# Hybrid decoder layer on eight cores: ScalarE stores the update maps, weight lists merged, joins of 32 columns, head sums in 64x64 products

## The edit

ScalarE issues the stores of the update maps right after it has copied them; SyncE keeps the gather, now ahead of the weight load of the same step. The inverted blocks go out in two stores, columns first, and the two expansions wait apart. Only odd blocks are joined, with 32 columns, in place in one buffer. The head sum is two 64x64 products. The attention's and the recurrence's weight items are one list, of which attention's SyncE, ScalarE and VectorE also load and split the recurrence's first two (K and R of pair 0).

```diff
@@ Weights / attention stage @@
+        items, self.attention_at = attention_items(d, m.xh, m.xl)
+        first, self.at = len(items), {}
+        self.EARLY = first + 2
...
-            for n in range(len(items)):
+            for n in range(weights.EARLY):
                 split.load(sp, n)
...
             store_output(DA_HEADS - 1)
+            for n in range(len(at), weights.EARLY):
+                split.hi(act, n)
...
             mix_gate(1, "mu_gate2")
+            for n in range(len(at), weights.EARLY):
+                split.lo(dve, n)
@@ recurrence stage, SyncE @@
             def gather(k):
-                sp.wait_ge(bm_out, k + 1)
-                for h in range(2):
-                    out = bass.AP(tensor=m.maps_out.tensor, offset=(k % 2) * NT * MAP_PITCH + h * HEAD_PITCH,
-                                  ap=[[CHUNK, CHUNK], [MAP_PITCH, NT], [1, CHUNK]])
-                    sp.dma_start(out, bmap[half_of(h), k % 2, :, :, :].rearrange("p c t n -> p (c t) n")
-                                 ).then_inc(packed[k % 2], 16)
                 sp.wait_ge(packed[k % 2], 32 * (k // 2 + 1))
...
             def scatter(k):
-                sp.wait_ge(substituted[k % 2], k // 2 + 1)
-                sp.dma_start(m.blocks_back[k % 2].rearrange("w q n -> q w n"), solved[:, k % 2, :, :]
-                             ).then_inc(unpacked[k % 2], 16)
-                sp.wait_ge(unpacked[k % 2], 16 * (k // 2 + 1))
+                sp.wait_ge(solved_cols[k % 2], k // 2 + 1)
+                sp.dma_start(m.blocks_back[k % 2, 0], solved[:, k % 2, 0, :]).then_inc(cols_stored[k % 2], 16)
+                sp.wait_ge(solved_rows[k % 2], k // 2 + 1)
+                sp.dma_start(m.blocks_back[k % 2, 1], solved[:, k % 2, 1, :]).then_inc(rows_stored[k % 2], 16)
+                sp.wait_ge(cols_stored[k % 2], 16 * (k // 2 + 1))
...
             for n in range(-1, GROUPS - 2, 2):
                 i = (n + 1) // G + 1
+                if maps_in(n) is not None:
+                    gather(maps_in(n))
                 if n % G == G - 1:
...
-                if maps_in(n) is not None:
-                    gather(maps_in(n))
@@ TensorE @@
-                mm(PS[:, CHAIN, :], m.c(C_HSUM), dirn[:, halves(half)], start=True, stop=True).then_inc(ksum_mm, 1)
+                for h in range(2):
+                    last = mm(PS[half_of(h), CHAIN, :], m.c(C_HSUM)[half_of(h), half_of(h)], dirn[half_of(h), halves(half)],
+                              start=True, stop=True)
+                last.then_inc(ksum_mm, 1)
...
             def grow32(n):
...
-                    last = mm(PS[half_of(h), CHAIN + cc, l * CHUNK:(l + 1) * CHUNK], TC32[half_of(cc), h, l, :],
+                    last = mm(PS[half_of(h), CHAIN + cc, l * ODD:(l + 1) * ODD], TC32[half_of(cc), h, l, :],
                               joined[half_of(cc), h, l, :], start=True, stop=True)
@@ ScalarE @@
+            def store_maps(k):
+                act.wait_ge(bm_out, k + 1)
+                if k >= 2:
+                    act.wait_ge(gathered[k % 2], 16 * (k // 2))
+                for h in range(2):
...
+                    act.dma_start(out, bmap[half_of(h), k % 2, :, :, :].rearrange("p c t n -> p (c t) n")
+                                  ).then_inc(packed[k % 2], 16)
...
                     copy_maps(maps, FRONT + 1)
+                    store_maps(maps)
@@ VectorE @@
-                    masked(joined[:, :, :, :], CHAIN, H_LEVEL).then_inc(x_out, 1)
+                    join(0).then_inc(x_out, 1)
...
-                    v.tensor_tensor(TH64[:, :, :, :], quads(both(CHAIN, 0, P)), TH32[:, :, :, :],
+                    at_level = TH[:, n % 2, :, :, ODD:CHUNK]
+                    v.tensor_tensor(at_level, both(CHAIN, 0, 2 * ODD).rearrange("p c (l i) -> p c l i", i=ODD), at_level,
                                     ALU.add).then_inc(t_out, 1)
@@ GpSimd, expand @@
-                pool.wait_ge(scattered[k % 2], 48 * (k // 2 + 1))
+                pool.wait_ge(heads_in[k % 2], 16 * (k // 2 + 1))
                 if n >= 2:
-                    pool.wait_ge(t_out, 2 * (n - 2) + 1)
+                    pool.wait_ge(qw_mm, n - 1)
```

More of the change, by code:

```diff
@@ L99, in shape_constants @@
     tiles += [r == c, r < c, r <= c, r // BLOCK == c // BLOCK]
-    tiles += [((c // s) % 2 == 1) & (r // s == c // s - 1) for s in LEVELS]
+    for s in LEVELS:
+        odd = c[:, (c[0] // s) % 2 == 1]
+        tiles.append(np.tile(r // s == odd // s - 1, 2))
     const = np.concatenate([np.asarray(t, np.float32) for t in tiles], axis=1)
@@ L202, in __init__, with take_raw @@
         self.order = [sum(it[2] is None for it in items[:n]) for n in range(len(items) + 1)]
-    def take_raw(self, ctx, slots):
-        raw = ctx.enter_context(self.nc.sbuf_tensor("raw_" + str(len(self.items)), [P, slots, D], F32))
-        self.raw = [raw[:, j, :] for j in range(slots)]
+    def take_raw(self, ctx, slots, places):
+        raw = ctx.enter_context(self.nc.sbuf_tensor("raw", [P, slots, D], F32))
+        self.raw = [raw[:, j, :] if j < slots else None for j in range(places)]
     def before(self, n):
@@ L259, in product, with attention_items, item, attention_stage @@
     return mm(out, left[1], right[0], start=False, stop=stop, skip_group_check=shared)
-def attention_stage(nc, m, d, lora):
+def attention_items(d, xh, xl):
+    GROUP = 4 * P
+    w_in = tile_rows(d["w_in"][0])
+    items, at = [], {}
+    def item(key, src, shape, targets=None):
+        at[key] = len(items)
+        items.append((src, shape, targets))
+    for half in range(2):
+        hs = slice(half * HALF, (half + 1) * HALF)
+        item(("x", 0, half), d["xT"][:, 0:1, hs], (1, HALF), (xh[:, 0:1, hs], xl[:, 0:1, hs]))
+        if half == 0:
+            item(("V", 0, 0), w_in[:, 0:1, 2 * D:2 * D + GROUP], (1, GROUP))
+    for k in range(1, KT):
+        item(("x", k), d["xT"][:, k:k + 1, :], (1, S), (xh[:, k:k + 1, :], xl[:, k:k + 1, :]))
+        if k == 1:
+            item(("V", 0, "second"), w_in[:, 1:2, 2 * D:2 * D + GROUP], (1, GROUP))
+        elif k % 2 == 0:
+            item(("V", 0, k // 2), w_in[:, k:k + 2, 2 * D:2 * D + GROUP], (2, GROUP))
+    for q in range(KT // 2):
+        item(("V", 1, q), w_in[:, 2 * q:2 * q + 2, 2 * D + GROUP:3 * D], (2, GROUP))
+    for h in range(DA_HEADS):
+        item(("K", h), w_in[:, :, D + h * P:D + (h + 1) * P], (KT, P))
+        for k in range(KT) if h == 0 else ():
+            item(("Q", k), w_in[:, k:k + 1, 0:D], (1, D))
+    item("lora", w_in[:, :, LW0:LG0], (KT, P))
+    item(("gate", 0), w_in[:, :, LG0:LG0 + P], (KT, P))
+    item(("gate", 1), w_in[:, :, GATE0 - P:GATE0], (KT, P))
+    return items, at
+def attention_stage(nc, m, d, lora, weights):
     PS, cols, keep, xh, xl = m.PS, m.cols, m.keep, m.xh, m.xl
@@ L269, in attention_stage @@
         sem = semaphores(nc, ctx, "a_")
[L271 to L297, removed]
+        split, at = weights.split, weights.attention_at
         def ahead(h):
             return [at["K", h]] if h < DA_HEADS else [at["lora"]] if h == DA_HEADS else [at["gate", 0], at["gate", 1]]
-        split = Split(nc, sem, items, [n % 4 for n in range(len(items))], 3)
-        split.take_raw(ctx, 4)
-        split.take_parts(ctx)
+        extra_raw = sb("extra_raw", [P, len(weights.EXTRA), D])
+        for j, slot in enumerate(weights.EXTRA):
+            split.raw[slot] = extra_raw[:, j, :]
         vtok = sb("v_tokens", [P, NT, D])
@@ L841, in recurrence_stage @@
         half_ready, keyed = sem("half_ready"), sem("keyed")
-        packed, gathered, substituted, unpacked, scattered = (
-            [sem(n + str(j)) for j in range(2)] for n in ("packed", "gathered", "substituted", "unpacked", "scattered"))
+        packed, gathered, solved_cols, solved_rows = (
+            [sem(n + str(j)) for j in range(2)] for n in ("packed", "gathered", "solved_columns", "solved_rows"))
+        cols_stored, rows_stored, heads_in, chunks_in = (
+            [sem(n + str(j)) for j in range(2)] for n in ("columns_stored", "rows_stored", "blocks_by_head_in", "blocks_by_chunk_in"))
         pchain = sem("pool_chain")
         own_mm, own_out = sem("own_maps_mm"), sem("own_maps_out")
-        first_ready, x_mm, x_out, t_mm, t_out = (sem(n) for n in ("first_ready", "x_mm", "x_out", "t_mm", "t_out"))
+        first_h, first_c, x_mm, x_out, t_mm, t_out = (
+            sem(n) for n in ("first_by_head", "first_by_chunk", "x_mm", "x_out", "t_mm", "t_out"))
         turn32_mm, turn32_out = sem("turn32_mm"), sem("turn32_out")
@@ L882, in half_of, with odd_blocks @@
             return slice(RW_HD * r, RW_HD * r + RW_HD)
+        def odd_blocks(x):
+            return x.rearrange("p (b two i) -> p b two i", two=2, i=BLOCK)[:, :, 1, :]
         def maps_in(n):
@@ L928, in scatter @@
                 sp.dma_start(diag_h[:, k % 2, :, :, :].rearrange("p c t i -> p (c t) i"), src
-                             ).then_inc(scattered[k % 2], 16)
+                             ).then_inc(heads_in[k % 2], 16)
```

(53 more changed lines are left out.)

40 lines of the change are left out of this document (20 added, 20 removed).

## The program it belongs to

```python
def step(state, inp):                       # RWKV-7, 16 heads of 64
    r_t, w_t, k_t, v_t, a_t, b_t = inp
    sa = einsum('bhvk,bhk->bhv', state, a_t)
    state = state * w_t + sa[..., None] * b_t + v_t[..., None] * k_t
    return state, einsum('bhvk,bhk->bhv', state, r_t)

kk = heads(kf * k_k)
kk = kk / max(sqrt(sum(kk ** 2, axis=-1)), 1e-12)    # head sums
```

## The kernel as it stood

| | |
|---|---|
| median of 3 runs | 1095.72 us (1090.03 to 1158.73) |
| the profiled execution's own time | 1091.84 us |
| its span, slowest core (3) | 1090.2 us |
| span, all cores | 1078.2 to 1090.2 us |
| busy: TensorE, VectorE, ScalarE, GpSimd | 92%, 56%, 46%, 25% |
| TensorE busy, 30 us stretches from 400 to 730 us | 27.90 to 30.00 us |
| TensorE busy, 730-760, 760-790, 790-820 us | 27.06, 27.13, 25.60 us |
| granted clock, 277-286 and 286-292 us | 0.55, 0.53 |
| barrier between attention and recurrence | at 277.2 us |
| GpSimd waiting for scattered blocks, 300-850 us | 121.4 us |

### Profiler output for the unedited kernel

How to read it: one execution, slowest core, us unless ns; L and a number is a source line. 1 busy time by engine, 2 the same in 40 slices (tenths; PEclk the granted TensorE clock), 3 DMA queues, 4 the chain that set the end, 5 groups by cost and what they waited for, 6 DMA issues and landing times. The chain is left out here.

```text
span 1090.2 us, 29713 instructions; the slowest of 8 cores (1078.2 to 1090.2 us)
## 1 busy us (share of the span) xinstructions
PE 1001.9 (92%) x11152; PEld 761.3 (70%) x11152; DVE 606.5 (56%) x980; ACT 503.3 (46%) x793; POOL 267.8 (25%) x686
## 2 busy tenths in 40 slices
PE   7999799999599999999999999998888998779995
PEld 6777567878487677677766777676667776657773
DVE  4221464555263555555564655566675377478886
ACT  4211333443454535354543544454665365557773
POOL 0100100000005455555444545554730000000000
PEclk9999899999799999999999999999999999989998
DMA  8811711000244111222222222213876299769990
GB/s 217 174 39 39 178 40 39 21 20 2 58 124 102 30 31 40 45 40 46 44 46 43 47 44 45 45 41 105 250 250 197 75 279 333 237 165 308 317 339 29
DMA packets 141994, 123.35 MB, mean 113 GB/s; under 512 B 71280, under 2 KB 112000, under 8 KB 141856
## 3 DMA queue, kind: packets, MB, share of 16 engines
q1 hardware_dynamic: 139504, 113.79, 37.6%
q0 software_dynamic: 1920, 6.09, 2.9%
q10 hardware_dynamic: 432, 1.57, 0.4%
HBM read 114.61 MB, written 6.83 MB: 111 GB/s over the span
## 5 line engine op out<-in xcount | busy, mean ns | idle before, releaser
L257 PE MATMUL PS<-x_high,high 128*128 128x512 f32 (+1 forms) x480 | 202.7, 422 | 9.9 <-DVE low L244 8.9
L259 PE MATMUL PS<-x_high,low 128*128 128x512 f32 (+1 forms) x480 | 181.2, 378 | 0.0
L258 PE MATMUL PS<-x_low,high 128*128 128x512 f32 (+1 forms) x480 | 180.6, 376 | 0.0
L244 DVE TENSOR_TENSOR low<-late_raw,high 128x1024 fp32r<-128x1024 f32 (+1 forms) x105 | 125.4, 1205 | 44.9 <-ACT high L238 41.9
L238 ACT CAST high<-late_raw 128x1024 fp32r<-128x1024 f32 (+1 forms) x105 | 107.3, 1033 | 41.5 <-PE PS L259 38.8
L2079 POOL TENSOR_TENSOR substitution_term<-blocks_inverted,blocks 64x15 f32<-64x15 f32 (+7 forms) x240 | 95.2, 397 | 115.5 <-DMA blocks<-maps_out 82.7
L257 PEld LDWEIGHTS PS<-x_high,high 128*128 128x128 f32 x480 | 90.9, 189 | 35.6 <-issue 15.2
L244 DVE TENSOR_TENSOR low<-raw,high 128x1024 fp32r<-128x1024 f32 (+1 forms) x54 | 65.0, 1205 | 87.7 <-ACT high L238 87.5
L259 PEld LDWEIGHTS PS<-x_high,low 128*128 128x128 f32 x480 | 91.1, 190 | 17.5
L258 PEld LDWEIGHTS PS<-x_low,high 128*128 128x128 f32 x480 | 91.6, 191 | 9.1 <-issue 0.5
L2081 POOL TENSOR_TENSOR blocks_inverted<-blocks_inverted,substitution_term 64x15 f32<-64x15 f32 (+7 forms) x240 | 84.6, 352 | 35.3 <-POOL substitution_term L2079 1.4
(11 more groups left out here) (326 smaller groups left out, 2000.3 us busy)
## 6 DMA issues: line engine op xcount, KB each, us to landing
raw<-in_w_in SPq DMA_DIRECT2D x50, 512.0 KB, 5.0
late_raw<-in_w_ffn_in SPq DMA_DIRECT2D x25, 512.0 KB, 10.2
late_raw<-in_w_in SPq DMA_DIRECT2D x16, 512.0 KB, 11.8
late_raw<-in_w_ckv SPq DMA_DIRECT2D x15, 512.0 KB, 7.4
more_raw<-in_w_ffn_in SPq DMA_DIRECT2D x15, 512.0 KB, 10.1
late_raw<-in_w_ffn_out SPq DMA_DIRECT2D x15, 512.0 KB, 9.6
maps_out<-update_maps SPq DMA_DIRECT2D x32, 128.0 KB, 4.1
late_raw<-in_w_co SPq DMA_DIRECT2D x8, 512.0 KB, 13.7
```

The source lines that it names most:

```text
L244: self.nc.vector.tensor_tensor(low, self.view(self.raw, self.raw_of[n], shape), high, ALU.subtract).then_inc(self.lo_out, 1)
L257: mm(out, left[0], right[0], start=start, stop=False, skip_group_check=shared)
L258: mm(out, left[0], right[1], start=False, stop=False, skip_group_check=shared)
L259: return mm(out, left[1], right[0], start=False, stop=stop, skip_group_check=shared)
```

## Measured

The edit saved 0.73% of the run time.

The changed kernel takes 1083.45 us (median of 20 runs, 1078.72 to 1093.39) against 1092.19 us before (20 runs): a ratio of 0.9927, 95% interval 0.9908 to 0.9946. That is 0.7% faster, about 8 us. (The ratio leaves out executions that a lower clock on one die made slow; the medians, 8.7 us apart, do not.) The kernel before had been timed at 1095.72 us in the three runs that the prediction started from.

A forecast was written before the change was run, and what follows sets the result against it. The prediction took TensorE to bound the recurrence. It summed 5 (boundary) + 1 (clock) + 5 (joins) + 3 (block solve) - 1 (ScalarE's issues) = 13 us off 1095.7, about 1083 us, range 1067 to 1094.

The forecast's parts named there:

- within 2%: Whole kernel: time predicted to stay within 2% of before, chance 0.76; faster by over 2% 0.20, slower by over 2% 0.04.
- the joins: TensorE in the recurrence: four of a group's batches stream 32 columns, not 64; under a third of 18 us, 5 us.
- the block solve: Recurrence: a shorter chain of transfers to TensorE takes about 3 us off its 5.1 us wait for GpSimd's blocks.
- the stage boundary: Barrier before the recurrence: early load and splits end TensorE's 7.32 us wait, barrier 2 to 3 us later; 5 us gained.
- TensorE bounds the recurrence: Recurrence: TensorE is busy 27.9 to 30.0 us of every 30 between 400 and 730 us; its real waits are short.
- The clock's term: Start of the recurrence: TensorE's clock rises sooner, perhaps 1 us more gained.
- The head sums: TensorE in the recurrence: the same 512 columns are streamed twice, side by side, so nothing is gained.
- ScalarE's stores: ScalarE, every second group: two store issues stand ahead of the copy of the solve's result; 1 us charged as loss.
- the way to a slower kernel: ScalarE's issues delay TensorE's awaited copy about 1 us in 16 groups, more with crowding: 1104 us; slower by over 2% 0.04.

## Review

### Why the prediction was right in its time and wrong in its terms

The change takes 0.7% off (1092.2 to 1083.5 us; 8.4 us in the traces, mean of the cores). The prediction said 1083 us and "within 2%", and both came; but it got to 1083 us by taking 13 us off 1095.7 us, the median of three runs, where twenty gave 1092.2 us. That the two errors, of the start and of the gain, cancel is luck. The direction was right. Of the gain, 6 us were forecast around the barrier and 7 us in the recurrence (5 for the joins, 3 for the block solve, 1 charged); the traces show 2.7 and 6.2 us, and 0.5 us lost behind. So the term that missed most is the stage boundary, and the recurrence came near its 7 us by terms that were off both ways.

**The main cause of the gain** is that TensorE no longer waits for GpSimd's inverted blocks in the recurrence: that wait was 4.9 us (mean of the cores) and is gone, and with all the transfers of the block solve put back the recurrence took 7.2 us more (470.5 in place of 463.3 us). These 7.2 us are what is left after the 3.6 us that the stores cost on ScalarE: with the stores issued by SyncE, ahead of the weight load, the recurrence took 459.7 us. Beside it the narrow joins give 3.3 us, and the early split 2.9 us (with it alone undone the recurrence began at 337.4 in place of 334.5 us). These do not add up: the narrow joins give their 3.3 us only once the wait is gone, and with the old transfers the recurrence was no shorter with them (470.5 against 469.5 us before). The other way round, with joins of 64 columns kept, the rest of the change took 2.9 us off the recurrence (469.5 to 466.6 us). By the traces the recurrence fell by 6.2 us, 3.0 us of it waits (17.2 to 14.2 us, the 4.9 us gone and 1.9 us new) and 3.2 us TensorE's own work.

**TensorE bounds the recurrence, and only its own work and its waits count.** Right, as far as a run shows it: a shorter way of the blocks that did not touch a wait of TensorE gave nothing. With one store for the inverted blocks in place of two the way of the blocks was 3.6 us longer (30.6 against 27.0 us) and the recurrence took 463.4 in place of 463.3 us.

**The stage boundary, 6 us forecast (5 for the wait, 1 for the clock), 2.7 us measured.** This is the step that failed most. It said that the wait of 7.32 us for the first K weights goes and that the barrier comes 2 to 3 us later. The barrier came 2.9 us later, as said. But 7.32 us was the wait of one core, the slowest of that execution; on the seven others it was 4.6 to 6.3 us (mean of all eight 5.4), and 5.08 us on the same core when the early split alone was undone. Across all cores the opening (barrier to the first transposes) fell by 5.6 us, the clock's share in it: the mean granted clock of that stretch was 0.89 to 0.92 before and 0.94 to 0.97 after. The clock's term of 1 us fits an estimate: on the mean core nine K products ran at the lower of the clock's two levels (1.2 and 2.4 GHz) before and four after, and each starts 0.43 us behind the last one in place of 0.23 us, which makes about 1 us. TensorE stood 5.7 us at the new barrier; at the old one it stood 2.7 us, and a second idle stretch of 4.6 to 7.3 us followed. The Trainium skill, "TensorE: Matmul & The Clock Gate", section "Why this matters for your kernels", advises against long idle stretches between bursts of products, since the clock falls in them. The trace agrees: behind the 5.7 us a product of 512 columns took 0.63 us where 0.39 us is usual.

**The joins, 5 us forecast, 3.3 us measured.** Products of 32 columns in place of 64 shortened a batch of sixteen from 0.28 to 0.25 us, and the mean of one from 230 or 235 to 224 ns. With joins of 64 columns put back the recurrence took 466.6 in place of 463.3 us. The forecast counted four batches of a group with half the columns, and there are five; one of the five, the turn of the 32-row inverse, got no closer to its successor (0.35 us both times). The forecast took under a third of at most 0.14 us a batch, and the run gives 0.02 us on the average, a seventh of the 0.14 us. The Trainium skill, "TensorEngine Tiling (Array Packing)", section "Instruction Overhead", puts a fixed cost of some 60 cycles on each matmul, so that a free dimension below 60 is no cheaper. The trace agrees in the main: half the columns took a tenth off the batch, not nothing.

**The head sums, nothing forecast.** Read from the traces only, no run took them alone: from the last projection product ahead of a head sum to the first one behind the carries it was 1.81 us before and 1.80 us changed, where ScalarE's stores do not delay it. The two streams run side by side, and the carries now overlap with them, but the end stays.

**The block solve, 3 us forecast.** The wait that it aimed at, 5.1 us for GpSimd's blocks, was rightly named, but only 3 us of it were counted; all of it went, and as TensorE's work shrank too, the wait with the old transfers would have been 7.1 us. What was not foreseen is that the change shortens the way twice over: with SyncE's stores, behind the weight load, alone put back TensorE waited 1.4 us, with the single block store alone put back 0.5 us. Either half is nearly enough.

**ScalarE's stores, 1 us charged, 3.6 us paid.** The mechanism was the one named as the way to a slower kernel: two issues hold ScalarE for 1.5 us and delay the copy of the solve's result, which TensorE needs, from 0.79 to 1.93 us behind the solve in the seven groups where a head sum follows, and to 1.29 us in the seven others with stores. The projection units between cover most of that, as forecast, but 0.2 us a group is left in the mean, 3.1 us in all; the rest of the 3.6 us is not placed. So the charge of 1 us was too small, and a full 1 us a group, as on the way to the slower kernel, was never paid. With the stores issued by SyncE, ahead of the weight load, and all else as changed, the kernel took 1079.54 us (ratio 0.9871, interval 0.9836 to 0.9906), 4 us under the changed one. The opening is shorter by 1 us as well (55.9 against 56.9 us), as in the two other kernels with SyncE's stores (55.8 and 56.1 us); what it consists of was not followed up. The Trainium skill, "DMA: Bandwidth & Descriptors", section "Issuing engines are not separate DMA queues", says that another issuing engine saves only sequencer time, as all share the same 16 DMA engines. The runs agree: the stores take the same way at the same speed from either (27.0 and 27.2 us from copy to expansion), and it is ScalarE's own time that was spent.

What stays open: the waits for ScalarE's copy of the tokens are 3.1 to 3.3 us in the changed kernel and four of the six others, and 2.7 us with joins of 64 columns or all transfers as before (2.8 us before). These and the 0.5 us behind the recurrence were not followed up; each kernel has one profiled execution.

### What to carry to other kernels

When a chain on other engines ends in a wait, compare its length with the moment at which the result is needed: beyond it each microsecond counts, below it none does, and two shortenings that overlap are not added. Getting an issue out from behind bulk loads can be had by reordering the queue, without moving it to another engine; an engine whose copies the busiest engine waits for is a dear place to issue from, even at half load. Size a boundary's wait on several cores, not on the slowest alone, and charge to it what the early work does to the barrier.

### What the runs showed of the hardware

- Products of 64x64 tiles with 32 columns in place of 64 start 0.25 us in place of 0.28 us behind one another by batches of sixteen (a join of 32 rows and its successor); at 128 columns a batch of the same tiles and count took 0.49 us (552.31 to 552.80 us in the kernel before). Below 64 columns the cost of such a batch hardly fell.
- Two store issues on ScalarE's queue took 1.27 us, and ScalarE began nothing for 1.50 us around them, between its copy and the activation behind.
- Two head-sum products on opposite quarters of the array let 64x64 products of the next step start between them, with no gain in time here (1.81 us before, 1.80 us after): in the changed kernel the first four carries' products start at 546.98 us, while head-sum products are still issued at 547.19 us.

```profile
546.98 0.33 PE L1348 MATMUL PS<-tokens,from_state_and_values 64*64 64x64 f32 x4
547.19 0.62 PE L1051 MATMUL PS<-key_direction,const_sb 64*64 64x512 f32 x2
547.62 0.37 PE L1348 MATMUL PS<-tokens,from_state_and_values 64*64 64x64 f32 x10
```
